# The attention over the caches ahead of the prompt's, the prompt's query tiles from the last to the first, and the output norm tile by tile

## What was changed

The streams' attention over the caches is put ahead of the prompt's, and the prompt's query tiles run from the last to the first, at other turns. The value buffer of the odd streams and the raw output weights move to other places, so that most of the output weights are loaded once the streams are through, on another queue. The norm of the attention output is done tile by tile (3, 2, 1, the streams, and 0 last, in the projection), between the turns of the prompt's attention; before, tiles 0 to 3 were done together behind the delta steps, and the streams' tile in the projection. Banks, the order of the transposes and the order of the weight splits follow this.

```diff
-        def attention_steps(eng, groups, heads, prompt, cache):
+        def attention_steps(eng, groups, heads, cache, prompt):
             yield from groups(eng)
             yield from heads(eng)
+            yield from cache(eng)
             yield from prompt(eng)
-            yield from cache(eng)
...
-        UNITS = [(qt, h) for qt in range(4) for h in range(HEADS)]
-
-        START = [2 * u if u < 12 else 26 + 3 * (u - 12) for u in range(len(UNITS))]
+        UNITS = [(qt, h) for qt in (3, 2, 1, 0) for h in range(HEADS)]
+
+        START = [3 * u if u < 6 else 18 + 2 * (u - 6) for u in range(len(UNITS))]
...
-        def att_turns(stages):
+        def att_turns(stages, beside=lambda turn: None):
 
             for turn in range(START[-1] + OUT + 1):
                 for stage, do in stages:
                     if turn - stage in AT_TURN:
                         do(AT_TURN[turn - stage])
-                yield
+                beside(turn)
+                yield
+
+        OD_TILES = (3, 2, 1, 4, 0)
+        TILE_OUT = {START[HEADS * (3 - qt) + HEADS - 1] + OUT: qt for qt in (3, 2, 1)}
+        ROOTS = START[11] + OUT + 3
...
+        def beside_act(act, turn):
+            if turn == 0:
+                od_square(act, 4)
+            elif turn - 1 in TILE_OUT:
+                od_square(act, TILE_OUT[turn - 1])
+            elif turn == ROOTS:
+                od_root(act, 0)
+
+        def beside_dve(dve, turn):
+            if turn == 1:
+                od_sum(dve, 4)
+            elif turn - 2 in TILE_OUT:
+                od_sum(dve, TILE_OUT[turn - 2])
+                if turn == ROOTS - 1:
+                    od_inverse(dve, 0)
+            elif turn == ROOTS + 1:
+                od_factor(dve, 0)
+            elif ROOTS + 2 <= turn < ROOTS + 6:
+                od_scale(dve, OD_TILES[turn - ROOTS - 2], range(HEADS))
...
                 if b >= 2:
                     sp.wait_ge(N["spv_mm"], b - 1)
                 elif b == 1:
-                    sp.wait_ge(N["pv_mm"], len(UNITS))
-                sp.dma_start(V_c[b % 2][:], cv[b]).then_inc(s_V[b % 2], 16)
+                    sp.wait_ge(N["o_mm"], 4)
...
         def wout_pool(pool):
 
             pool.wait_ge(N["og_done"], TT * HEADS)
-            pool.wait_ge(N["spv_mm"], STREAMS - 2)
...
-            pool.dma_start(raw_o[0][:], w_out[:, :, 0:BANK]).then_inc(s_wo[0], 16)
-            pool.wait_ge(s_wo[0], 16)
...
         def wout_sync(sp):
             sp.wait_ge(N["kt_mm"], 4 * STREAMS)
             sp.wait_ge(N["spv_mm"], STREAMS)
-            sp.dma_start(raw_o[1][:], w_out[:, :, BANK:D]).then_inc(s_wo[1], 16)
+            sp.dma_start(raw_o0[:], w_out[:, :, 0:BANK]).then_inc(s_wo[0], 16)
+            sp.dma_start(raw_o1[0][:], w_out[:, 0:KT // 2, BANK:D]).then_inc(s_wo[1], 16)
+            sp.wait_ge(s_wo[1], 16)
+            sp.wait_ge(N["og_done"], TT * HEADS)
+            sp.dma_start(raw_o1[1][:], w_out[:, KT // 2:KT, BANK:D]).then_inc(s_wo[1], 16)
...
-        BEHIND = {0: range(TT, TT + 3), 1: range(TT + 3, 2 * TT)}
+        BEHIND = {1: range(TT, TT + 3), 2: range(TT + 3, 2 * TT)}
 
         def out_bank(n):
-            return n if n < TT else TT + (n - TT) % 3
+            return (5, 6, 7, 1, 3)[n] if n < TT else TT + (n - TT) % 3
...
-        SPLITS = [(0, 0), (0, 1), (0, 2), (1, 0), (0, 3), (1, 1), (0, 4), (1, 2), (0, 5), (1, 3),
-                  (0, 6), (1, 4), (0, 7), (1, 5), (1, 6), (1, 7)]
+        SPLITS = [(0, 0), (0, 1), (0, 2), (0, 3), (0, 4), (1, 0), (1, 1), (0, 5), (1, 2), (0, 6),
+                  (1, 3), (0, 7), (1, 4), (1, 5), (1, 6), (1, 7)]
...
         def wout_act(act):
+            od_square(act, 0)
             for n in range(TT):
                 out_act(act, n)
```

More of the change, by code:

```diff
@@ L978, in build @@
         head_par = small.put("head_par", [P, 2, HEADS])
-        gates = small.put("gates", [P, 20, TT, HEADS])
+        gates = small.put("gates", [P, 22, TT, HEADS])
         ba = small.put("ba", [P, TT, 8])
@@ L1044, in build @@
         q_bd = a1.put("q_bd", [P, STREAMS, HEADS, 32])
+        kt_at = a1.at
         KTc = a1.put("KTc", [P, HEADS, PAST])
@@ L1049, in build, with V_c @@
                nc.alloc_sbuf_tensor_at("K_c1", [P, 4, BANK], F32, offset=k_at)]
-        V_c = a2.put("V_c", [P, 4, BANK])
-        V_c = [V_c, nc.alloc_sbuf_tensor_at("V_c1", [P, 4, BANK], F32, offset=v_at)]
+        V_c0 = a2.put("V_c", [P, 4, BANK])
+        def V_c(slot, k):
+            return V_c0[:, k] if slot == 0 else \
+                tok[:, k // 2, 4 + 4 * (k % 2):8 + 4 * (k % 2), :].rearrange("p h d -> p (h d)")
         V_n = [a2.put("V_n0", [STEP, BANK]), a1.put("V_n1", [STEP, BANK])]
@@ L1058, in build @@
         pTn = a2.put("pTn", [STEP, P])
[L1059 to L1062, removed]
+        od_sq = nc.alloc_sbuf_tensor_at("od_sq", [P, 4, BANK], F32, offset=kt_at)
+        raw_o0 = nc.alloc_sbuf_tensor_at("raw_o0", [P, KT, BANK], F32, offset=d_at)
+        raw_o1 = [nc.alloc_sbuf_tensor_at(f"raw_o1{i}", [P, KT // 2, BANK], F32, offset=at)
+                  for i, at in enumerate((k_at, tok_at + 8192))]
+        raw_out = lambda half, k: raw_o1[k // 4][:, k % 4, :] if half else raw_o0[:, k, :]
         wout = Region(nc, d_end - 8192, d_end)
@@ L1487, in build @@
         (G_BETA, G_G, G_CUM, G_TOT, G_EC, G_ER, G_ET, G_RQ, G_RK, G_KB, G_KBG, G_KD, G_QD, G_A,
-         G_B, G_C, G_D, G_SSQ, G_SSK, G_E) = range(20)
+         G_B, G_C, G_D, G_SSQ, G_SSK, G_E, G_OD, G_OV) = range(22)
         gt = lambda i: gates[:, i]
@@ L2084, in att_turns, with od_square @@
                         do(AT_TURN[turn - stage])
+                beside(turn)
                 yield
+        OD_TILES = (3, 2, 1, 4, 0)
+        OD_AT = {t: i for i, t in enumerate(OD_TILES)}
+        SQUARED = {4: 1, 3: 2, 2: 3, 1: 4, 0: 6}
+        SUMMED = {4: 1, 3: 2, 2: 3, 1: 4, 0: 8}
+        OD_SLOT = {4: 0, 3: 1, 2: 2, 1: 3, 0: 0}
+        TILE_OUT = {START[HEADS * (3 - qt) + HEADS - 1] + OUT: qt for qt in (3, 2, 1)}
+        ROOTS = START[11] + OUT + 3
+        def od_square(act, t):
+            act.wait_ge(N["pv_copied"], 1 if t == 4 else HEADS * (4 - t) + 1)
+            if t == 0:
+                act.wait_ge(N["od_chain"], SUMMED[4])
+            nc.scalar.activation(od_sq[:, OD_SLOT[t], :], q_tok[:, t, :], ACT.Square)\
+                .then_inc(N["od_act"], 1)
@@ new lines, in od_sum, with od_inverse @@
+        def od_sum(dve, t):
+            dve.wait_ge(N["od_act"], SQUARED[t])
+            link(dve, "od_chain", SUMMED[t], V.tensor_reduce(
+                gates[:, G_OD, OD_AT[t], :],
+                od_sq[:, OD_SLOT[t], :].rearrange("p (h d) -> p h d", d=P), AX.X, ALU.add))
+        OD_PART = (slice(0, 4), slice(4, 5))
+        def od_inverse(dve, part):
+            g, n = (lambda i: gates[:, i, OD_PART[part]]), (4, 8)[part]
+            link(dve, "od_chain", n + 1, V.tensor_scalar(g(G_OV), g(G_OD), 1.0 / P, EPS, ALU.mult,
+                                                         ALU.add))
+            V.reciprocal(g(G_SSK), g(G_OV)).then_inc(N["od_chain"], 1)
@@ new lines, in od_root, with od_factor @@
+        def od_root(act, part):
+            act.wait_ge(N["od_chain"], (6, 10)[part])
+            nc.scalar.activation(gates[:, G_SSQ, OD_PART[part]], gates[:, G_SSK, OD_PART[part]],
+                                 ACT.Sqrt).then_inc(N["od_act"], 1)
+        def od_factor(dve, part):
+            g = lambda i: gates[:, i, OD_PART[part]]
+            dve.wait_ge(N["od_act"], (5, 7)[part])
+            link(dve, "od_chain", (7, 11)[part], V.tensor_scalar(g(G_E), g(G_SSQ), 1.0 - LAM_INIT,
+                                                                 None, ALU.mult))
@@ new lines, in od_scale @@
+        def od_scale(dve, t, heads):
+            for h in heads:
+                V.scalar_tensor_tensor(q_tok[:, t, hc(h)], q_tok[:, t, hc(h)],
+                                       gates[:, G_E, OD_AT[t], h:h + 1], diff_gain[:], ALU.mult,
+                                       ALU.mult).then_inc(N["od_done"], 1)
+        def beside_act(act, turn):
[5 more added lines that the diff above has]
+                od_root(act, 0)
@@ L2098, in scores @@
                     pe.wait_ge(N["probs"], 2 * (u - 1))
-                if u >= 15:
-                    pe.wait_ge(N["pv_copied"], u - 2)
+                if 3 <= u <= 6:
+                    pe.wait_ge(N["pv_copied"], u - 1)
                 for m in range(MAPS):
@@ L2116, in transposes @@
                     pe.wait_ge(N["p_copied"], u)
-                if u >= 2:
-                    pe.wait_ge(N["pv_copied"], min(u, 12) - (u < 12))
+                pe.wait_ge(N["pv_copied"], u if u >= 6 else 1)
                 for k in range(qt + 1):
@@ L2127, in values @@
                     pe.wait_ge(N["probs"], 2 * min(u + 2, len(UNITS)))
-                elif u:
-                    pe.wait_ge(N["pv_copied"], u)
+                else:
+                    pe.wait_ge(N["pv_copied"], u + 1)
```

(94 more changed lines are left out.)

## What the kernel has to compute

```python
x = x + 0.5 * swiglu(rms_norm(x, ffn1_norm), ...)
proj = rms_norm(x, mix_norm) @ w_in
o_gdn, ... = gated_deltanet(...)          # group A: 4 heads, delta rule
q, k = rope(rms_norm(dq)), rope(rms_norm(dk))     # group B: 4 heads, two maps of 64 each
if k_hist is None:                        # the prompt: 4 query tiles of 128, block-causal
    o_diff = diff_attention_prompt(q, k, v, lam)
else:                                     # the streams: 512 cached keys and 16 new ones
    o_diff = diff_attention(q, concat(k_hist, k), concat(v_hist, v), None, lam)
# diff_attention: (softmax(s[0]) - lam * softmax(s[1])) @ v
o_diff = rms_norm(o_diff, diff_out_norm) * (1.0 - lam_init)    # the output norm, per head
x = x + concat(o_gdn, o_diff) @ w_out
x = x + 0.5 * swiglu(rms_norm(x, ffn2_norm), ...)
```

## Where the time went without the edit

| what | value |
| --- | --- |
| time, median of 3 runs | 1462.66 us (1460.92 to 1464.55) |
| the profiled execution's own time, and its span | 1462.42 us, 1460.6 us |
| TensorE matmul busy | 1373.2 us, 94% |
| VectorE busy | 896.0 us, 61% |
| ScalarE busy | 675.8 us, 46% |
| GpSimd busy | 364.4 us, 25% |
| moved by DMA | 127.27 MB, mean 87 GB/s |

### Profiler output for the unedited kernel

One profiled execution on the slowest core, in us unless ns is written; L12 is line 12 of the kernel. 1 busy time (PEld: TensorE's weight loads), 2 busy tenths in 40 slices (PEclk: granted clock), 3 DMA queues, 4 the chain that ended last, 5 costly groups with the idle time before them and its releaser, 6 DMA issues.

```text
span 1460.6 us, 24367 instructions
## 1 busy us (share of the span) xinstructions
PE 1373.2 (94%) x8677; PEld 1243.3 (85%) x8677; DVE 896.0 (61%) x1482; ACT 675.8 (46%) x1278; POOL 364.4 (25%) x240
## 2 busy tenths in 40 slices
PE   5999999999997999999997978789999999999999
PEld 5999999988786998787886864468999999998787
DVE  6976666644446666637456666545786667654444
ACT  5555555433334553543355532443555555543332
POOL 2555555400000000212132331000455555520000
PEclk9999999999997999999999999799999999999999
DMA  6222222270101422011021025680122222235000
GB/s 208 79 87 86 83 83 82 86 284 0 29 0 30 144 72 91 29 59 31 28 102 59 1 83 165 227 289 0 58 88 87 86 86 86 86 123 193 26 10 36
DMA packets 139254, 127.27 MB, mean 87 GB/s; under 512 B 3781, under 2 KB 107845, under 8 KB 139196
## 3 DMA queue, kind: packets, MB, share of 16 engines
q1 hardware_dynamic: 136684, 117.15, 25.1%
q0 software_dynamic: 2512, 9.34, 2.0%
HBM read 115.83 MB, written 10.39 MB: 86 GB/s over the span
## 4 chain that ended last, share of the span: by engine, by line
PE 87%; DVE 8%; ACT 2%; issue 2%; DMA 1%; POOL 0%; SPq 0%; DVEq 0%; ACTq 0%
PE psum_all L943 23%; PE psum_all L945 23%; PE psum_all L944 23%; PE psum_all L953 6%; PE psum_all L1838 2%; PE psum_all L1826 2%; PE psum_all L513 1%; PE psum_all L2104 1%; PE psum_all L1948 1%; PE psum_all L1830 1%; PE psum_all L1775 1%; DMA K_c<-cache_k 1%; PE psum_all L2246 0%; PE psum_all L2131 0%; DVE x_norm L463 0%
## 5 line engine op out<-in xcount | busy, mean ns | idle before, releaser
L943 PE MATMUL psum_all<-hw_hi,gu_op 128*128 128x320 f32 x1200 | 371.9, 310 | 2.5 <-DVE gu_op L580 2.5
L945 PE MATMUL psum_all<-hw_hi,gu_op 128*128 128x320 f32 x1200 | 372.1, 310 | 0.0
L944 PE MATMUL psum_all<-hw_lo,gu_op 128*128 128x320 f32 x1200 | 370.6, 309 | 0.0
L943 PEld LDWEIGHTS psum_all<-hw_hi,gu_op 128*128 128x128 f32 x1200 | 226.3, 189 | 3.2 <-DVE gu_op L580 2.7
L944 PEld LDWEIGHTS psum_all<-hw_lo,gu_op 128*128 128x128 f32 x1200 | 228.1, 190 | 0.0
L945 PEld LDWEIGHTS psum_all<-hw_hi,gu_op 128*128 128x128 f32 x1200 | 225.5, 188 | 0.0
L828 POOL TENSOR_TENSOR w_sum<-raw_gu 128x512 f32<-128x512 f32 x80 | 140.9, 1761 | 226.6 <-DVE gu_op L595 222.3
L595 DVE TENSOR_TENSOR gu_op<-w_sum,gu_op 128x512 fp32r<-128x512 f32 x160 | 160.9, 1006 | 57.1 <-ACT gu_op L591 51.8
L943 PE MATMUL psum_all<-wd_hi,a_hi 128*128 128x512 f32 x440 | 171.4, 390 | 1.7 <-DVE x_tok L961 1.7
L944 PE MATMUL psum_all<-wd_lo,a_hi 128*128 128x512 f32 x440 | 171.2, 389 | 0.0
L945 PE MATMUL psum_all<-wd_hi,a_lo 128*128 128x512 f32 x440 | 171.2, 389 | 0.0
(11 more groups left out here) (360 smaller groups left out, 2484.7 us busy)
## 6 DMA issues: line engine op xcount, KB each, us to landing
raw_gu<-ffn_w_gu SPq DMA_DIRECT2D x80, 512.0 KB, 4.6
wd<-ffn_w_down SPq DMA_DIRECT2D x2, 4096.0 KB, 21.0
raw_b<-w_in SPq DMA_DIRECT2D x8, 1024.0 KB, 5.2
K_c<-cache_k SPq DMA_DIRECT2D x8, 1024.0 KB, 7.6
V_c<-cache_v SPq DMA_DIRECT2D x8, 1024.0 KB, 5.6
wd<-ffn_w_down SPq DMA_DIRECT2D x2, 3584.0 KB, 12.4
raw_cv<-w_in SPq DMA_DIRECT2D x13, 512.0 KB, 3.9
wd<-ffn_w_down SPq DMA_DIRECT2D x6, 1024.0 KB, 5.0
```

What stands on the lines that cost most here:

```text
L943: nc.tensor.matmul(out, lhs_hi, rhs_hi, start=start, stop=False, skip_group_check=True)
L944: nc.tensor.matmul(out, lhs_hi, rhs_lo, start=False, stop=False, skip_group_check=True)
L945: return nc.tensor.matmul(out, lhs_lo, rhs_hi, start=False, stop=stop, skip_group_check=True)
```

## Measured

New time over old: 1.0052, so slower.

The changed kernel is slower: 1470.55 us median (1470.05 to 1472.44, 5 runs) beside 1463.09 us (1460.92 to 1465.52, 5 runs) for the kernel before, ratio 1.0052, 95% interval 1.0037 to 1.0066. Timed again beside other kernels it had 1469.44 us against 1463.34 us, ratio 1.0040 (1.0025 to 1.0055). The forecast was 1457 us, and the time lies just outside the range that went with it.

The account below looks back on a forecast made before the run. Chains through VectorE and ScalarE, not TensorE, were taken to bind, with 44 us idle to win from. Plus 7, plus 5, minus 15 and minus 2 gave minus 5: 1457 us, 8 in 10 between 1443 and 1470.

Parts of the forecast that it names:

- the way to the other side: Cache loads come later than the streams want, TensorE blocks in order, one-buffer softmax stays 4 us a unit: about 1469 us; slower 0.25.
- That chains, not TensorE, bind the stage: Between 763 and 968 us chains through VectorE and ScalarE end last, leaving TensorE idle 44 us in all.
- The work that goes into the first part, plus 17 us: First stretch: about 41 us of the prompt's TensorE work goes out, 58 us of streams come in: plus 17.
- That the larger turns fill about 10 idle us there: First stretch: larger turns with less VectorE work fill about 10 of 18.4 idle us, leaving plus 7 net.
- The middle, plus 5 us: Middle: three streams give way to six or seven of the largest prompt units, which load VectorE more: plus 5 us.
- The tail, minus 15 us: End of the attention: nine smaller units at 3.2 us, 29 us, and about 6 us to drain, against 50: minus 15.
- The output norm: Forecast to run beside the tail's small prompt units; no time of its own was given.
- The projection's start, minus 2 us: Output projection: first half of weights loaded before wanted; its start, 6 us before with 2.8 idle, hardly moves: minus 2.
- The order of the query tiles: End of the attention: after the change, small prompt units are left alone there; counted within the tail's minus 15 us.

## Afterwards

### Why the prediction was wrong

The change moves the attention over the caches ahead of the prompt's and was forecast at 1457 us, 5 us faster; it was 6.1 to 7.5 us slower. The stage that it rearranges, from the transposes of the prompt's queries to the first product of the output projection, grew from 213.6 to 218.8 us. The first product of the delta streams' states divides it into a first part (121.5 us before, 134.2 after) and a second (92.1 and 84.5 us).

**The main cause.** The change removes almost no work; it could win only from the 44.1 us in which TensorE stood in this stage, and that time stayed, at 45.2 us, while TensorE's busy time rose by 4.0. It met two costs that the forecast's sum did not count. At the head, the streams now begin at once, and TensorE stood 4.6 us for the first stream's keys, whose load is requested only behind the transposes and the stores of the new keys and values. At the end, the prompt's last units stand alone, and each passes maximum, combination and exponentials through one buffer, one engine at a time, with TensorE partly at its lower clock. Each was taken away by itself: with the first keys requested early the stage took 214.4 us (time 1462.30 us against 1464.16 before, ratio 0.9992), with a second buffer for the softmax 210.8 us (1461.66 us, 0.9993). Without both it took 204.9 us (1457.00 us against 1463.34, 0.9950), so these two decide between a loss and a gain. The forecast had named both, late cache loads and the one-buffer chain, but only as the way to the other side, at 1469 us; its sum put the load at nothing and took the units' pace from another place.

**That chains, not TensorE, bind the stage: right.** Idle and busy time say so, and so does the second buffer, which adds no work and takes 7.5 us from the second part.

**The work that goes into the first part, plus 17 us: right.** TensorE's busy time there rose from 101.0 to 117.3 us, 16.3.

**That the larger turns fill about 10 idle us there: this step failed.** The net was put at plus 7 and measured 12.8. VectorE's work in the first part did fall, from 74.2 to 63.6 us, and the gaps of the delta rule did close, by 8.1 us if the load's wait is set aside (20.4 to 16.9 less 4.6); but the wait ate the rest, and idle time fell by 3.5 us. The wait could have been a term of the sum: in the kernel before, the same load was requested at the same place in the order, at 762.3 us, and was first used at 866.6. The Trainium skill (DMA: Bandwidth & Descriptors, Rules for kernel authors) says to issue a transfer early, compute, and wait for it late; the runs agree, 4.4 us of the stage for one request moved up.

**The middle, plus 5 us: too high, and it hid a miss.** The streams' states took 34.4 us beside prompt units, 33.3 us beside cache streams. VectorE was the load that the forecast feared: TensorE's waits for the states' own products on it rose from 3.7 to 8.6 us. But TensorE also had 2.8 us less to do there, and only five units had begun by the end of the states, not six or seven.

**The tail, minus 15 us: this step failed too.** From the end of the streams' states to the last product of the attention it went from 53.7 to 43.8 us, minus 10. The forecast was nine units at 3.2 us and 6 us to drain the last, 35 us. Eleven units were left, 6.4 us more, and 2.9 us passed before the first of them. The last one took 8.9 us from its scores to the end of its last product, about the 3.2 and 6 that had been allowed. That the mean pitch came out at 3.2 us is luck: it had been read between two units beside delta work, and here it is the mean of two other things. The first three steps took 12.3 us, with VectorE all but full of the delta group's gated norm and the softmax, and a second buffer did not change them. The other seven took 2.8 us each, and 1.9 with the second buffer. The output norm, forecast to run beside this, lay in the last unit's way as well. In ScalarE's timeline of the changed kernel its root (L2126) stands ahead of the copies that TensorE's next step waits for:

```profile
966.08 1.28 ACT L2126 ACT_TABLE_LOAD   x1
967.37 0.21 ACT L2126 ACTIVATE gates<-gates 128x16 f32<-128x16 f32 x1
967.49 0.26 ACT L2259 ACTIVATE pT<-psum_all 128x128 f32<-128x128 f32 x1
```

TensorE stood 2.0 us for these copies. What the norm costs there was not measured by itself.

**The projection's start, minus 2 us: the sign was wrong.** Between the last product of the attention and the first of the projection it went from 5.1 to 6.3 us. In it, 20 transposes that took 2.40 us before took 4.45 us. Here is the window over them, before and after:

```profile
962.30:964.70 2.40, 2.38 (x24) 2.14 (x20) 1.10 (x2) 2.29 (x5) 0.51 (x1) 1.00 0.73 126
970.60:975.10 4.50, 4.42 (x21) 4.05 (x19) 4.43 (x13) 3.32 (x7) 0.00 (x0) 0.53 0.00 0
```

A granted clock of 0.53 is all but wholly the lower of the two levels, 1.2 and 2.4 GHz; before, the same transposes had 1.00. The clock had fallen at about 954.7 us. Here is what TensorE did ahead of that:

```profile
940.00:947.00 7.00, 3.39 (x29) 2.50 (x26) 4.06 (x11) 3.57 (x13) 0.00 (x0) 1.00 1.04 414
948.00:955.00 7.00, 3.70 (x32) 2.74 (x30) 4.26 (x15) 4.36 (x15) 0.00 (x0) 0.96 0.06 24
```

It was busy for 3.70 of the last 7 us, and for 3.39 of 7 us a little earlier, where the clock held at 1.00; these rows don't show what decides. The Trainium skill (TensorE: Matmul & The Clock Gate, Part 1: The HAM clock gate) gives the lower level as the one that follows a stretch of idling; the rows agree in so far as TensorE stood for about half of the time ahead of the fall, never for more than 1.4 us at once. So standing at the end was paid twice, as waiting and as slower matmuls: with the second buffer alone, 3.3 of the 7.5 us came back as busy time, at a granted clock of 0.87 instead of 0.82 in the second part. The 20 transposes still took 4.47 us there.

**The order of the query tiles** was taken as what leaves small units at the end. It did not matter that way: with the streams first and the tiles in their old order the second part took 84.5 us too, since fewer but larger units stood alone (eight at 4.4 us). In the kernel before, the new order by itself cost 2.0 us of the stage (1465.91 us against 1464.16, ratio 1.0023).

**What isn't settled.** The stage accounts for 5.2 us of 6.1 to 7.5. In both traces of the changed kernel the stage also began 4.5 and 4.8 us later than before, behind code that the change doesn't touch, and with the first keys requested early it began 0.4 us sooner than before: so of the 7 to 9 us by which that edit lowered the time only the 4.4 of the stage are shown to be the load's. Both traced executions of the changed kernel were the slowest of their five, so the share of this in the median is open. The norm tile by tile and the output weights' load in its new place were not run by themselves. The second buffer was not tried in the kernel before either, so a part of what it won need not be a cost of the change.

### What to carry to other kernels

Idle time of the engine that does most of the work is a bound on what reordering can win, not an estimate: say for each gap which chain fills it afterwards, and whether the work left alone at the end has a shorter chain than the work it replaces. When a phase is moved forward, follow its first load: a request that lay early enough for the old place can be the first thing that the new one waits for. Where work is to stand alone, look whether its chain goes through one buffer: here a second one took a third off the step of the units that really stood alone, and nothing off those beside the gated norm.

### What the runs showed of the hardware

The start of the kernel, code that the change doesn't touch, came in two lengths. In both traces of the changed kernel, with the second buffer alone and with the old tile order, the first product of the feed-forward began at 23.7 to 23.95 us; in the kernel before, with the new tile order alone and in both kernels that request the first keys early, at 19.7 to 21.6 us. One group of eight transposes in it took 1.97 us in the first four traces and 1.09 to 1.10 in the others, and VectorE then kept the product waiting 3.9 instead of 2.5 us. The landing of the second load of x does not go with this: 7.6 us in the changed kernel and 5.6 in the kernel before, but 7.6 also with early keys and second buffer together. Two traces of one kernel agreed to 0.01 us, so it looks like a property of the program; what in it decides this stays open.

The late start does not by itself make the stage late. With the second buffer alone and with the old tile order the stage began 0.9 and 0.7 us later than before (at 754.75 and 754.53 us against 753.83), the rest having been made up in between; in the changed kernel it began at 758.35 and 758.67 us. Why only these two traces kept the delay isn't shown.

A matmul group's busy time is no fixed price: the prompt's 80 value products took 12.3 us in the first part of the kernel before, at a granted clock of 0.94, and 15.5 us in the second part of the changed kernel, at 0.82.

Each load of a table on ScalarE (ACT_TABLE_LOAD) in this stage took 1.28 us, in every trace; the changed kernel has one beside other work at 781.8 us and one in the last unit's way at 966.1.
